# Ten late modulation tiles moved from VectorE to GpSimd, and VectorE's late tiles in three buffers

### Which function is being tuned?

```python
mod = (jax.nn.silu(c) @ w_ada[layer] + b_ada[layer]).reshape(c.shape[0], 1, N_MOD, D_MODEL)
y, yc = token_mixer(modulate(x, mod, 0), modulate(xc, mod_c, 0), ...)   # attention heads and mLSTM heads, w_out
x = layer_norm(ALPHA * x + mod[..., 2, :] * y, ln1_g[layer], ln1_b[layer])
f = conv_ffn(modulate(x, mod, 3), w_up[layer], ffn_conv_w[layer], ffn_conv_b[layer], w_down[layer])
x = layer_norm(ALPHA * x + mod[..., 5, :] * f, ln2_g[layer], ln2_b[layer])   # the late tiles are mod[5]
```

### What was edited?

Of the 32 late tiles the last ten are now fetched and summed by GpSimd, with two operations each, into an accumulator of its own, in two buffers that lie where `tG` and the end of `wrow` are written later; so ScalarE's copy to `wrow` waits for GpSimd's sums. VectorE keeps 22: 2 in attention's tiles as before, 6 instead of 9 after them, 2, 2 and 1 beside the heads instead of 2, 2 and 2, and 9 instead of 15 in the G loop. Its buffers are three, instead of five (four in the G loop). GpSimd also issues VectorE's fetches: tiles 0 to 2 before its own work, then one behind each of its own tiles from the fourth on, the rest behind them. SyncE's fetches behind the G loop wait for VectorE's 22 tiles only.

```diff
--- before.py
+++ after.py
@@ -170,17 +170,18 @@
 assert _m == IN_STREAM * KT
 LATE = (ADA_PARTS - IN_STREAM) * KT
 
-LATE_TILES, LATE_AFTER, LATE_HEADS, LATE_SUMS = [1, 1, 0, 0, 0], 9, [2, 2, 2, 0], 15
+POOL_LATE = 10
+LATE_TILES, LATE_AFTER, LATE_HEADS, LATE_SUMS = [1, 1, 0, 0, 0], 6, [2, 2, 1, 0], 9
 LATE_FRONT = sum(LATE_TILES) + LATE_AFTER + sum(LATE_HEADS)
-assert LATE_FRONT + LATE_SUMS == LATE
-LATE_KB = [-12, -8, 36, -4, 80]
+LATE_DVE = LATE - POOL_LATE
+assert LATE_FRONT + LATE_SUMS == LATE_DVE
+LATE_KB = [-8, 36, -4]
 
 
 def late_slots():
     slots, last = [], [-1] * len(LATE_KB)
-    for m in range(LATE):
-        free = range(len(LATE_KB) if m < LATE_FRONT else 4)
-        s = min(free, key=lambda i: last[i])
+    for m in range(LATE_DVE):
+        s = min(range(len(LATE_KB)), key=lambda i: last[i])
         slots.append((s, last[s], sum(x[0] == s for x in slots)))
         last[s] = m
     return slots
@@ -339,6 +340,8 @@
     dve_w = [at(f"dve_w{i}", [P, ADA], kb) for i, kb in enumerate((194.5625, 152, 156, 164, 168))]
     late_w = [at(f"late_w{i}", [P, ADA], kb) for i, kb in enumerate(LATE_KB)]
     dve_acc = [at(f"dve_acc{i}", [P, ADA], kb) for i, kb in enumerate((160, 172))]
+    pool_w = [at(f"pool_w{i}", [P, ADA], kb) for i, kb in enumerate((76, 80))]
+    pool_acc = at("pool_acc", [P, ADA], -12)
     late_acc = [at(f"late_acc{i}", [P, ADA], kb) for i, kb in enumerate((194.5625, 181))]
     mod_row = [at("mod_row0", [4, 512], 203), at("mod_row1", [4, 512], 205)]
     mod_row5 = at("mod_row5", [4, 512], 148.75)
@@ -437,7 +440,8 @@
     mask_in = sem("mask_in")
     dve_w_in = [sem(f"dve_w_in{s}") for s in range(ADA_SLOTS)]
     late_in = dve_w_in[1:] + dve_w_in[:1]
-    dve_ada_done, pool_own = sem("dve_ada_done"), sem("pool_own")
+    pool_in = late_in[3:]
+    dve_ada_done, pool_own, pool_summed = sem("dve_ada_done"), sem("pool_own"), sem("pool_summed")
     dve_summed, row_in, row_ready, row_sent = (sem(x) for x in ("dve_summed", "row_in", "row_ready", "row_sent"))
     dve_own = sem("dve_own")
     mem_in = sem("mem_in")
@@ -641,7 +645,7 @@
                         fetch_stream(n)
 
             sp.wait_ge(g_done, KT)
-            sp.wait_ge(dve_ada_done, ADA_PARTS * KT)
+            sp.wait_ge(dve_ada_done, IN_STREAM * KT + LATE_DVE)
             sp.dma_start(res[:], io["x_own"]).then_inc(fold_in, 16)
             for n in (12, 14, 13):
                 fetch_stream(n)
@@ -698,7 +702,7 @@
                 slot, former, _ = LATE_SLOT[m]
                 if former >= 0:
                     pool.wait_ge(dve_ada_done, IN_STREAM * KT + former + 1)
-                elif slot > 1:
+                elif slot > 0:
                     pool.wait_ge(split_done, NS)
                 if former < 0:
                     pool.wait_ge(dve_ada_done, IN_STREAM * KT - ADA_SLOTS + slot + 1)
@@ -706,11 +710,45 @@
 
             for m in range(IN_STREAM * KT):
                 fetch(m)
-            for m in range(LATE):
-                fetch_late(m)
-
             def tt(dst, a, b, op):
                 return nc.gpsimd.tensor_tensor(dst, a, b, op)
+
+            pool_chain = Chain(pool, pool_summed)
+
+            def fetch_own(x):
+                if x == 0:
+                    pool.wait_ge(split_done, NS)
+                    pool.wait_ge(dve_ada_done, IN_STREAM * KT)
+                if x >= 2:
+                    pool_chain.need(max(2 * (x - 2) + 1, 1))
+                m = LATE_DVE + x
+                pool.dma_start(pool_w[x % 2][:], io["ada25"][IN_STREAM + m // KT, m % KT]).then_inc(pool_in[x % 2], 16)
+
+            def add_own(x):
+                w, k = pool_w[x % 2], (LATE_DVE + x) % KT
+                fills = len(range((4 + x % 2) % ADA_SLOTS, IN_STREAM * KT, ADA_SLOTS))
+                pool.wait_ge(pool_in[x % 2], 16 * (fills + x // 2 + 1))
+                if x == 0:
+                    mm = nc.gpsimd.tensor_scalar(pool_acc[:], w[:], cT[:, k:k + 1], None, ALU.mult)
+                else:
+                    pool_chain.after(nc.gpsimd.tensor_scalar(w[:], w[:], cT[:, k:k + 1], None, ALU.mult))
+                    mm = tt(pool_acc[:], pool_acc[:], w[:], ALU.add)
+                pool_chain.mark(mm)
+
+            for m in range(3):
+                fetch_late(m)
+            fetch_own(0)
+            fetch_own(1)
+            fetched = 3
+            for x in range(POOL_LATE):
+                add_own(x)
+                if x + 2 < POOL_LATE:
+                    fetch_own(x + 2)
+                if x >= 3:
+                    fetch_late(fetched)
+                    fetched += 1
+            for m in range(fetched, LATE_DVE):
+                fetch_late(m)
 
             own_chain = Chain(pool, pool_own)
 
@@ -965,6 +1003,7 @@
                     keep_weights(ML_HEADS - 1)
 
             act.wait_ge(r_done, 1)
+            act.wait_ge(pool_summed, 2 * POOL_LATE - 1)
             nc.scalar.activation(wrow[:, 0, :], ps[:, 6, 0:HROWS], ACT.Copy)
             nc.scalar.activation(wrow[:, 1, :], ps[:, 7, 0:HROWS], ACT.Copy).then_inc(r_kept, 1)
             act.wait_ge(r_kept, 1)
@@ -1671,9 +1710,11 @@
 
             def sum_late():
 
-                pe.wait_ge(dve_ada_done, KT * ADA_PARTS)
+                pe.wait_ge(dve_ada_done, IN_STREAM * KT + LATE_DVE)
+                pe.wait_ge(pool_summed, 2 * POOL_LATE - 1)
                 sum_rows(6, late_acc[0], 0, True, False)
-                sum_rows(6, late_acc[1], 1, False, True).then_inc(dve_summed, 1)
+                sum_rows(6, late_acc[1], 1, False, False)
+                sum_rows(6, pool_acc, 1, False, True).then_inc(dve_summed, 1)
 
             for n in range(UNITS.index(("q", 0, 0)), NU):
                 kind, c, half = UNITS[n]
```

### What does the profiler show before the change?

The page is one execution under the profiler, slowest core; times in us unless marked ns, Lnnn a source line. Parts: engine busy times, 40 slices in busy tenths (PEclk is TensorE's granted clock), DMA queues, the critical chain, the costliest instruction groups (busy, mean ns, idle before and its releaser), DMA issues.

```text
span 1010.7 us, 12580 instructions; the slowest of 8 cores (996.2 to 1010.7 us)
## 1 busy us (share of the span) xinstructions
PE 871.0 (86%) x4540; PEld 459.6 (45%) x4540; DVE 349.2 (35%) x484; ACT 190.7 (19%) x321; POOL 119.2 (12%) x211
## 2 busy tenths in 40 slices
PE   3588899988889796989869997999999999887764
PEld 0245566565547685466758423333333333322211
DVE  0132316987567676468767404000000000000002
ACT  0131313431121211235312001011111111100100
POOL 0000001122122222011001000022211221200000
PEclk9988899998999999999999998999999999999998
DMA  8999996979999999966799699999999999999995
GB/s 257 329 340 330 330 322 195 316 232 321 312 320 310 316 323 302 335 220 244 250 325 355 221 309 345 317 333 343 342 335 335 348 339 336 341 346 336 337 347 194
DMA packets 60247, 313.01 MB, mean 310 GB/s; under 512 B 7224, under 2 KB 7904, under 8 KB 36308
## 3 DMA queue, kind: packets, MB, share of 16 engines
q1 hardware_dynamic: 41674, 244.95, 72.0%
q0 software_dynamic: 18432, 67.12, 20.3%
q10 hardware_dynamic: 80, 0.13, 0.0%
HBM read 311.55 MB, written 0.57 MB: 309 GB/s over the span
## 4 chain that ended last, share of the span: by engine, by line
PE 40%; DMA 28%; SPq 17%; DVE 8%; issue 4%; ACT 2%; DVEq 0%; POOL 0%; POOLq 0%; ACTq 0%
SPq L593 17%; DMA dve_w<-ada 13%; PE ps L1997 11%; DMA wada<-ada 8%; PE ps L1920 4%; DMA ring<-stream 3%; DVE dve_acc L1171 3%; PE ps L1937 3%; PE ps L1904 2%; PE ps L1549 2%; DMA wv<-w_v 2%; PE ps L1540 2%; PE ps L1756 2%; DMA raw<-z_w 2%; PE ps L1798 1%
## 5 line engine op out<-in xcount | busy, mean ns | idle before, releaser
L1997 PE MATMUL ps<-ring,x 128*64 128x512 f32 x704 | 163.2, 604 | 1.8 <-DMA ring<-stream 1.8
L1171 DVE SCALAR_TENSOR_TENSOR dve_acc<-dve_w,cT_s,dve_acc 128x1024 f32<-128x1024 f32 x90 | 115.4, 1282 | 64.6 <-DMA dve_w<-ada 61.4
L2043 PE MATMUL ps<-ring,h_all 128*64 128x512 f32 x352 | 86.0, 611 | 29.5 <-DMA ring<-stream 29.5
L1997 PEld LDWEIGHTS ps<-ring,x 128*64 128x64 f32 x704 | 46.8, 137 | 98.8 <-issue 98.0
L694 POOL DMA_DIRECT2D dve_w<-ada x96 | 51.2, 533 | 339.3 <-DVE dve_acc L1171 173.6
L1500 DVE TENSOR_TENSOR res_f<-ps,gain_f 128x1024 f32<-128x1024 f32 x1 | 1.2, 1224 | 259.9 <-PE ps L2095 259.9
L1549 PE MATMUL ps<-wada,cpad 128*32 128x512 f32 x256 | 42.8, 746 | 38.5 <-DMA wada<-ada 38.5
L2043 PEld LDWEIGHTS ps<-ring,h_all 128*64 128x64 f32 x352 | 25.0, 138 | 87.3 <-issue 87.2
L1075 DVE TENSOR_TENSOR w_lo<-raw,w_hi 128x1024 fp32r<-128x1024 f32 x22 | 26.9, 1221 | 107.8 <-ACT w_hi L769 107.5
L1574 PE MATMUL ps<-hT_hi,w_hi 128*128 128x256 f32 x112 | 33.9, 303 | 26.9 <-DVE w_lo L1075 26.9
L1920 PE MATMUL ps<-ring,x 128*32 128x512 f32 x352 | 46.9, 605 | 0.0
(11 more groups left out here) (289 smaller groups left out, 1305.2 us busy)
## 6 DMA issues: line engine op xcount, KB each, us to landing
ring<-stream SPq DMA_DIRECT2D x147, 1024.0 KB, 28.9
dve_w<-ada POOLq DMA_DIRECT2D x96, 512.0 KB, 9.5
wada<-ada SPq DMA_DIRECT2D x32, 1024.0 KB, 14.7
raw<-z_w SPq DMA_DIRECT2D x54, 512.0 KB, 9.7
late_w<-ada POOLq DMA_DIRECT2D x32, 512.0 KB, 8.6
wv<-w_v SPq DMA_DIRECT2D x16, 512.0 KB, 9.5
xT_s<-xT SPq DMA_DIRECT2D x4, 1536.0 KB, 18.9
xnat_s<-xnat SPq DMA_DIRECT2D x16, 384.0 KB, 14.8
```

The source lines that it names most:

```text
L1171: nc.vector.scalar_tensor_tensor(acc[:], w[:], cT[:, k:k + 1], acc[:], ALU.mult, ALU.add)\
L1997: mm = nc.tensor.matmul(ps[r * OWN:(r + 1) * OWN, bank, :], x1[:, k + e, NT - OWN:], w[:, e * 512:(e + 1) * 512], start=first and e < 2, s ...
L2043: mm = nc.tensor.matmul(ps[r * OWN:(r + 1) * OWN, c, :], h_all[:, x, :], w[:, cols.start + r * step:cols.stop + r * step], start=(x == 0), ...
```

### How fast was the old version?

| stretch of core 7, us | what runs | PE busy | DVE busy | DMA share | GB/s |
|---|---|---|---|---|---|
| 395 to 425 | attention | 23.34 of 30 | 12.05 | 1.01 | 320 |
| 425 to 450 | attention's end | 21.11 of 25 | 16.94 | 0.63 | 211 |
| 450 to 480 | four heads | 29.16 of 30 | 22.21 | 0.73 | 261 |
| 480 to 500 | G loop begins | 16.48 of 20 | 14.28 | 0.72 | 256 |
| 500 to 530 | G loop | 21.10 of 30 | 20.38 | 0.94 | 309 |
| 530 to 565 | G loop | 35.00 of 35 | 26.91 | 0.81 | 284 |
| 565 to 600 | output projection | 34.62 of 35 | 5.61 | 0.97 | 295 |
| 640 to 790 | MLP | 150.00 of 150 | 0.00 | 0.99 | 336 |
| 790 to 965 | MLP, down projection | 154.33 of 175 | 3.13 | 1.00 | 341 |

### What happened to the run time?

New time over old: 1.0258, so slower.

The changed kernel takes 1039.75 us (median of four runs, 1036.07 to 1041.21), where the kernel before takes 1014.45 us beside it. The ratio is 1.0258, with a 95% interval of 1.0228 to 1.0289. The profiled execution took 1040.43 us.

What follows compares the result with a forecast made beforehand. Transfers bind from the MLP on, the path through TensorE and VectorE in attention and heads, whose shift moves the weights behind it. Delay of 6.5 + 2 less 3.3 us of gain, about +5, gives 1021 us, range 1009 to 1036.

Steps and rivals of the forecast that it cites:

- its likeliest case: Whole kernel: slower by over 0.3%, chance 0.60, against 0.22 for faster by over 0.3% and 0.18 for within 0.3%.
- 6.5 us were forecast: First head: its product, at 455.96 us before, starts near 462.5 because VectorE's tile 7 lands near 461.
- 4 us for GpSimd's two operations: GpSimd's late tiles: about 4 us a tile, from an estimate of 2.3 us for 1024 columns.
- landings of 4.0 to 8.6 us: Late tiles' transfers: time to landing, taken from the profile of the kernel before.
- a pace of 5 to 7 us: GpSimd's own tiles: fetch, landing and sum in two buffers per tile; fourth summed near 434 us, eighth near 455.
- +2 us behind it: Heads: tiles 8 and 9 hold the second head as tile 7 holds the first, some 2 us more.
- less 3.3 us: Total gain set against the delays: about 1.3 us beside the heads and 2 us at the G loop's end.
- attention's share at 0.63 to 0.73: Attention and heads: DMA share only this high, so the path there runs through TensorE and VectorE, not transfers.
- the 2 us forecast: End of the G loop: gain of 2 us because SyncE no longer waits for the last sum.
- 1.3 us of gain: Beside the heads: gain of about 1.3 us as VectorE has fewer late sums.

Runs made afterwards that it cites:

- the kernel with VectorE's sums later: Against the changed kernel, VectorE sums one tile instead of six after attention's tiles, one beside each head, 15 in the G loop; 1015.57 us, ratio 1.0091.

### Why was the prediction wrong?

**The main cause.** The change costs 25 us because GpSimd issues VectorE's late tiles in one program with its own sums, so that VectorE, which must sum eight of them before the first mLSTM head, waits for GpSimd's landings and arithmetic. From attention's first maximum to the first head's product it took 47.2 us before and 75.8 us after the change (means of eight cores). With the same work of GpSimd but only three of VectorE's sums ahead of the first head it took 47.1 us and the kernel 0.9% more than before instead of 2.6%. With GpSimd's ten tiles left out and everything else as changed it took 46.9 us.

**The mechanism was forecast, and its direction.** The prediction said that VectorE's tile 7 would go out only behind GpSimd's eighth tile and would hold up the first head, and slower was its likeliest case. The chain that ended last shows just this order.

**The step that failed is the size of that wait.** The first head came 28.6 us later, where 6.5 us were forecast. The prediction took 4 us for GpSimd's two operations, landings of 4.0 to 8.6 us and a pace of 5 to 7 us, and from them +6.5 us at the first head, +2 us behind it, less 3.3 us, for 1021 us with an upper end of 1036. Counted from the last of the 96 sums before attention, it had GpSimd's fourth sum done after 29 us and the eighth after 50 us. On the slowest core of the changed kernel they were done after 43 and 71 us, and these 21 us make nearly the whole 22 us that the wait was forecast too short. Three terms were too small:

- The first landing. GpSimd's first tiles went out at 400.19 us and the wait on them ended at 417.9 us: 17.7 us, not at most 8.6. SyncE issued 2.5 MB of its own (one ring unit and four tiles of tokens) at 399.8 to 407 us, and the DMA share from 395 to 425 us is 1.01. The trace of before had shown that this stretch is full: its DMA share there is 1.01 too, and the five late tiles fetched from 393 to 407 us landed after 15.7 to 21.2 us. The prediction put attention's share at 0.63 to 0.73, which is that of attention's end and of the heads, and took the median landing as its upper end.
- The operations. The addition was sized well (2.3 us estimated, 2.34 us measured). The multiplication by a column was given the rest of 4 us, some 1.7 us, without a row for it, and took 2.85 us.
- The turn. The sums of a tile, two issues of 0.53 to 0.60 us, and about 0.5 us until the addition's end is seen follow one another, and with 5.3 us of operations they make 7.1 us, just above the 5 to 7 us of the forecast; four turns from the fourth tile to the eighth are 28 us instead of 21.

Leaving out all but 16 columns of GpSimd's operations, from its second tile on, took 16.8 us off the wait; leaving out its ten tiles altogether took off the other 12.1 us, which were mostly their landings and issues. The forecast had room for neither in full.

**The side effects were small, as forecast, but not all of them were forecast.** The G loop (the loop over 16 blocks k) gave back 2.3 us, near the 2 us forecast, but partly by luck: that gain was to come from SyncE's first fetch behind the loop, which waited for the last sum. It did wait before (0.1 us behind that sum in the mean of the cores) and no longer does (it went out 7.4 us ahead of `hid`, the normalising of the heads, instead of 5.0), but from `hid` to the end the kernel took 442.6 us against 442.2; the 2.3 us lie inside the loop. In the two kernels that keep 15 sums in the loop it took 82.0 and 81.8 us, in the four others with nine sums 79.8 to 80.4, before 82.7. For the heads +2 us of waits and 1.3 us of gain had been forecast, 0.7 us together; they took 1.9 us more. TensorE had been busy 6.62 of 30 us while it waited; its granted clock was 0.66 in that window and 0.50 in the 7 us after it, the lower of its two levels (1.2 of 2.4 GHz), where the kernel before has 1.00 in its heads. The first 16 matmuls behind the first head's sums (`ps<-wm,uT`) took 3.52 us, where they took 1.84 us before.

**VectorE's operations were held up by GpSimd's, which the prediction left out.** A late sum took up to 2.35 us on the slowest core instead of 1.28. That is a second cost, and a small one: where nothing waited for a fetch, GpSimd's operations on all columns cost 0.55%, some 5.5 us, over the same kernel with 16 columns (the intervals of the two ratios, 1.0057 to 1.0125 and 1.0013 to 1.0059, just touch). Part of it came again through the lower clock: behind such a delay 16 matmuls took 3.46 us at a granted clock of 0.68, where they took 1.81 us before. The Trainium skill, in "SBUF — State Buffer", section "SBUF: two separate sides", says that VectorE and GpSimd share a pair of ports under an exclusive lock, which the operation that starts first keeps for its whole length, and that an operation of VectorE with two inputs in SBUF blocks fully while one of GpSimd that reads SBUF holds it. For GpSimd's addition the trace agrees: a late sum that began 1.1 us after the addition did ended 1.07 us after the addition's end (2.31 us in all). For GpSimd's multiplication by a column it does not, as told below.

### What carries over to other kernels?

An engine that issues the fetches of another and also computes makes the other wait for its own landings and operations, whatever buffers are free: put fetches that a critical step needs ahead of the work, or on a queue of their own (which no run here tried), and check for each consumer which fetch is the last it needs and what stands before it. Fetches moved ahead need buffers that are free by then: with VectorE's fetches from GpSimd's first turn on, the first head came 18.5 us sooner, but on two of eight cores GpSimd then stood 5.0 and 6.4 us with its own sums until one of three buffers was free. Before moving work to an idle engine, ask where the relieved one had been on the path: here VectorE had idled 4.97 us before the first head, so taking sums away could win next to nothing there. Size a landing from the stretch in which the fetch goes out (here 17.7 us), not from the median over the span (8.6 us).

### What did the runs show of the hardware?

GpSimd's two operations hold VectorE's late sums up differently. The late sum of the changed kernel at 452.43 us began 0.97 us into GpSimd's multiplication by a column (451.46 us, 2.85 us long) and took its usual 1.28 us, wholly inside it. The sum at 458.88 us began 0.33 us into one (458.55 us) and took 1.88 us. Both fit a hold of about 0.9 us at the start of the multiplication and none afterwards (458.55 + 0.93 + 1.28 = 460.76, the end of the second sum). The addition of two tiles holds to its end: the sum at 462.65 us, begun inside an addition that ran from 461.55 to 463.89 us, ended at 464.96 us.

```profile
461.55 2.34 POOL L714 TENSOR_TENSOR pool_acc<-pool_acc,pool_w 128x1024 f32<-128x1024 f32 x1
```

VectorE's operation with a single input in SBUF is held too, and by both: the scaling of `wsum`, 0.62 us alone, took 2.38 us when an addition of GpSimd had begun 0.37 us before it, and 1.75 us when it began 1.51 us into a multiplication (440.16 us, 2.85 us long); it ended 0.40 us after the one and 0.41 us after the other. So the multiplication does hold this operation to its end, while past its first 0.9 us it lets a late sum, with two inputs, through. Why is open.

The other direction shows in the kernel with VectorE's sums later, on core 1:

```profile
452.01 4.32 POOL L734 TENSOR_SCALAR pool_w<-pool_w,cT_s 128x1024 f32<-128x1024 f32 x1
452.35 1.27 DVE L1210 SCALAR_TENSOR_TENSOR late_acc<-late_w,cT_s,late_acc 128x1024 f32<-128x1024 f32 x1
```

VectorE was already in an operation with two inputs (451.41 us, 1.02 us long) when the multiplication began, and its late sum followed at once. Here the sum took its usual time, and the multiplication took 4.32 us instead of 2.85, ending 2.71 us after the sum. No run was made for this direction by itself.
